# Shared expert's first gate and up product issued inside the mixer's block

**Trace summary.** How to read it: one execution, slowest core, us unless ns; L and a number is a source line. 1 busy time by engine, 2 the same in 40 slices (tenths; PEclk the granted TensorE clock), 3 DMA queues, 4 the chain that set the end, 5 groups by cost and what they waited for, 6 DMA issues and landing times. The chain is left out here.

```text
span 2131.9 us, 33562 instructions
## 1 busy us (share of the span) xinstructions
PE 1988.9 (93%) x9013; PEld 1495.5 (70%) x9013; DVE 1489.1 (70%) x2484; ACT 1301.5 (61%) x2152; POOL 404.3 (19%) x309
## 2 busy tenths in 40 slices
PE   7998898999999999999978999999999999999994
PEld 6886697667777677777746556756767767777772
DVE  3766667568887788877746137567878778788884
ACT  3544473347787778777743224336777777787874
POOL 0000230012222222222213000001222222222221
PEclk9999999899999999999988999999999999999997
DMA  6320214359999999999974110437999999999994
GB/s 194 134 79 1 69 39 175 131 179 376 367 367 355 352 358 376 370 349 363 354 227 156 54 40 1 172 123 281 354 346 368 361 340 354 365 376 369 376 365 146
DMA packets 181033, 541.72 MB, mean 254 GB/s; under 512 B 26432, under 2 KB 57568, under 8 KB 180832
## 3 DMA queue, kind: packets, MB, share of 16 engines
q1 hardware_dynamic: 150688, 460.65, 57.9%
q0 software_dynamic: 25248, 69.25, 12.9%
q10 hardware_dynamic: 5024, 10.91, 1.3%
HBM read 506.75 MB, written 54.10 MB: 263 GB/s over the span
## 5 line engine op out<-in xcount | busy, mean ns | idle before, releaser
L1830 DVE TENSOR_TENSOR gu_l<-ring,gu_h 128x1024 fp32r<-128x1024 f32 x512 | 610.8, 1221 | 86.0 <-ACT gu_h L1694 75.8
L1694 ACT CAST gu_h<-ring 128x1024 fp32r<-128x1024 f32 x512 | 523.7, 1062 | 74.8 <-DMA ring<-in_moe_w_up 56.6
L1609 PE MATMUL bank<-gu_h,xgT_l 128*128 128x512 f32 x1024 | 416.0, 406 | 0.0
L1611 PE MATMUL bank<-gu_h,xgT_h 128*128 128x512 f32 x1024 | 403.4, 394 | 0.0
L1610 PE MATMUL bank<-gu_l,xgT_h 128*128 128x512 f32 x1024 | 402.0, 393 | 0.0
L1958 POOL DMA_INDIRECT xg<-h_rows,list_idx x128 | 149.6, 1169 | 902.0 <-issue 435.9
L1661 PE MATMUL bank<-ring,hmT_f 128*128 128x512 f32 x536 | 273.4, 591 | 0.0
L1701 ACT CAST down_h<-ring 128x1024 fp32r<-128x1024 f32 x128 | 134.1, 1047 | 223.8 <-PE bank L1661 118.8
L1836 DVE TENSOR_TENSOR down_l<-ring,down_h 128x1024 fp32r<-128x1024 f32 x128 | 156.9, 1225 | 106.6 <-ACT down_h L1701 106.1
L1611 PEld LDWEIGHTS bank<-gu_h,xgT_h 128*128 128x128 f32 x1024 | 193.8, 189 | 43.6
L1977 POOL DMA_INDIRECT moe_sum<-y,out_idx x128 | 193.6, 1512 | 161.9 <-issue 153.5
(11 more groups left out here) (386 smaller groups left out, 3019.0 us busy)
## 6 DMA issues: line engine op xcount, KB each, us to landing
ring<-in_moe_w_gate SPq DMA_DIRECT2D x256, 512.0 KB
ring<-in_moe_w_up SPq DMA_DIRECT2D x256, 512.0 KB
ring<-in_moe_w_down SPq DMA_DIRECT2D x256, 512.0 KB
ring<-in_a_w_in SPq DMA_DIRECT2D x32, 512.0 KB
ring<-in_x SPq DMA_DIRECT2D x8, 512.0 KB, 6.3
ring<-in_a_w_out SPq DMA_DIRECT2D x8, 512.0 KB
moe_sum<-y ACTq DMA_DIRECT2D x8, 512.0 KB, 7.1
ring<-moe_sum SPq DMA_DIRECT2D x8, 512.0 KB, 4.8
```

The source lines that it names most:

```text
L1609: nc.tensor.matmul(out, lhsT=xl, rhs=wh, start=k == 0, stop=False)
L1611: last = nc.tensor.matmul(out, lhsT=xh, rhs=wh, start=False, stop=k == KD - 1)
L1694: nc.scalar.copy(gu_h[:, c, :, :], gate_up_cols(gate_slot, c * CH // 2, CH // 2)).then_inc(gu_hi.sem, 1)
L1830: nc.vector.tensor_tensor(gu_l[:, c, :, :], gate_up_cols(gate_slot, c * CH // 2, CH // 2), gu_h[:, c, :, :].bitcast(F32), ALU.subtract).th ...
```

**Starting point.**

- time, median of 3: 2134.94 us (2131.61 to 2135.66)
- profiled execution: 2133.7 us, span 2131.9 us
- TensorE matmul busy: 1988.9 us (93%)
- VectorE busy: 1489.1 us (70%)
- ScalarE busy: 1301.5 us (61%)
- DMA, mean over the span: 254 GB/s
- share of the chain that ended last: PE 15%, the SyncE queue 11%, DMA 5%

**Task.**

```python
h = layer_norm(DN_ALPHA * h + mix, ln1_g[layer], ln1_b[layer])
ffn = moe_ffn(h, ...)          # 64 experts, top 8 with group limiting, plus one shared expert
h = layer_norm(DN_ALPHA * h + ffn, ln2_g[layer], ln2_b[layer])

def swiglu(x, wg, wu, wd):
    return (jax.nn.silu(x @ wg) * (x @ wu)) @ wd

def moe_ffn(x, w_router, router_bias, w_gate, w_up, w_down, ws_gate, ws_up, ws_down):
    xf = x.reshape(B * L, D)
    idx, w = route(xf, w_router, router_bias)
    y = routed_experts(xf, idx, w, w_gate, w_up, w_down) + swiglu(xf, ws_gate, ws_up, ws_down).astype(F32)
```

**Modification.** The gate and up product of tile 0 leaves the start of `moe` and is issued in the mixer's block, after the router product of the third tile and ahead of the fourth tile's transposes. The waits for its weights move with it. The other three tiles stay where they are. Some semaphores of a path for overfull experts, which takes no part in these runs, are given other names.

```diff
+            def pe_shared_first(pe):
+
+                for j in range(2):
+                    unit_wait(pe, u0 + 4 + j)
+                pe.wait_ge(hT_copied.sem, hT_copied.base + 2)
+                gate_slot = slot_of(u0 + 4)
+                for k in range(KD):
+                    j, c0 = divmod(k * FE, HALF)
+                    w = ring[:, gate_slot + j, :].rearrange("p (g c) -> p g c", g=2)[:, :, c0:c0 + FE]
+                    last = nc.tensor.matmul(bank[0][:, :], lhsT=h_moe[layer][:, k, 0:P], rhs=w, start=k == 0, stop=k == KD - 1)
+                    if (k + 1) % (KD // CH_GU) == 0:
+                        last.then_inc(gu_ready.sem, 1)
+
@@ mixer_out, tensor
                     pe_router(pe, layer, TT - 2)
+                    pe_shared_first(pe)
                     pe_rows(pe, TT - 1)
                     pe_router(pe, layer, TT - 1)
@@ pe_gate_up
-                if shared:
-                    if r == 0:
-                        arrived(pe, 0)
-                        arrived(pe, 1)
-                else:
+                if not shared:
                     pe.wait_ge(xgT_copied.sem, xgT_copied.base + 2 * r + 2 + 8 * i)
@@ moe, tensor
-                    pe_gate_up(pe, 0, 0, True)
                     pe_gate_up(pe, 1, 0, True, lambda: pe_tokens_T(pe))
                     pe_hm_T(pe, 0, 0, True)
```

More of the change, by code:

```diff
@@ L1998, in moe @@
                 ov = {"own": after(x_done, 2 * TT), "lists": after(p5_ready, 2 * TT), "slots": after(p5_copied, 2 * TT), "index": after(i5_ready, 2 * TT), "column": after(t_ready, 2 * TT),
-                      "gathered": after(t_copied, 2 * TT), "slot_w": after(p6_ready, 2 * TT), "rowsT": after(p6_copied, 2 * TT), "rowsT_copied": after(i6_ready, 2 * TT), "gate_up": after(y_done64, 2 * TT),
+                      "gathered": sem("over_gathered"), "slot_w": after(p6_ready, 2 * TT), "rowsT": after(p6_copied, 2 * TT), "rowsT_copied": after(i6_ready, 2 * TT), "gate_up": after(y_done64, 2 * TT),
                       "silu": after(ktok_ready, 2 * TT), "product": after(k_scaled, 2 * TT), "hmT": after(v_scaled, 2 * TT), "hmT_copied": after(attn_masked, 2 * TT), "down": after(uw_ready, 2 * TT),
-                      "result": after(uw_copied, 2 * TT), "added": after(scan_ready, 2 * TT)}
+                      "result": after(uw_copied, 2 * TT), "added": sem("over_added"), "free": after(scan_ready, 2 * TT), "weights": after(t_copied, 2 * TT)}
             else:
@@ L2005, in moe @@
                       "product": after(hm_done, TT + E), "hmT": after(hmT_ready, TT + E), "hmT_copied": after(hmT_copied, TT + E), "down": after(down_ready, TT + E), "result": after(y_done, E), "added": after(scattered, 16 * E)}
-            ov["free"], ov["weights"] = sem(f"over_free{layer}"), sem(f"over_weights{layer}")
+                ov["free"], ov["weights"] = sem("over_free"), sem("over_weights")
             def over_passes(eng, before_pass, expert, after_pass=lambda p: None):
```

**Predicted.** The chain of waits was taken to run through TensorE in program order. Per layer, 0.9 us sooner at full clock with 1.8 us slow clock paid again made 0.9 later, about +1.8 us in all: 2136.5 us, range 2131 to 2142.

**After the run.** About level: a run takes 0.22% more time than it did.

The changed kernel takes 2138.49 us (median of 9 runs, 2136.87 to 2141.99) against 2135.11 us for the kernel before in 9 runs beside it. The ratio is 1.0022, 95% interval 1.0013 to 1.0031, which is 2.8 to 6.6 us slower. The profiled execution took 2140.23 us, its span is 2138.4 us.

A forecast was written before the change was run, and what follows sets the result against it.

The forecast's parts named there:

- the scores would start about 3.3 us later: End of the mixer's block: ScalarE's 2.08 us store copy becomes its last work, so the scores start near 1404.6.
- the fourth tile's router product would run at full clock: Mixer's block: the clock stays up, so the fourth tile's transposes and router product (2.00 us) win some 2 us back.
- TensorE would wait several microseconds for the token table and come out with its clock down: Next block: table comes near 1413.7, TensorE waits several us with half a tile done; clock probably down afterwards.
- at full clock the second tile's product would end 0.9 us sooner in each layer: Other half of tile 1 would end near 1417.4 at full clock, against 1418.33 before: 0.9 us earlier.
- 1.8 us would be paid for the slow clock: After TensorE's table wait: of the 2.9 us slow-clock cost before, an estimated 1.8 are paid again.
- each layer would so come out 0.9 us later: Entry to the experts: with the slow clock paid again, 0.9 us later; layer 0 should move like layer 1.
- the mis-sized term: Both layers' entry to the experts: layer 0 taken to move alike, giving a sum of about +1.8 us.
- the likeliest case, within 0.2%: Whole kernel: time within 0.2% of before, chance 0.64; slower by over 0.2% had 0.20.
- a clock which stays up would turn the change into a gain of 0.9 us in each layer: Rival: clock stays up across TensorE's wait, VectorE's lists keep pace; about 0.9 us gained per layer. Faster by over 0.2%: 0.16.

**Why the kernel became slower, and why the prediction was mostly right.**

The main cause: the moved product is much longer than the gap it was put in, so the routing starts later. TensorE idled 2.39 us there, and the product takes 6.9 us. So the fourth tile's transposes, its router product and its store copy all move back, and the scores, with which the routing begins, start 3.05 us later in layer 0 and 3.39 us later in layer 1 (13.22 us after the third tile's router product instead of 10.17 and 9.83).

The second part is TensorE's slow clock, which keeps it from making that up. Ahead of VectorE's token table, the result of the routing that TensorE transposes half-way through the second tile's shared product, TensorE now has 6.9 us less to do. But it can't use that: it waits 5.45 and 3.77 us for the table, and its clock is down after that wait. The second tile's remaining eight instructions took 6.41 and 5.30 us, where the kernel before took 3.60. The stretch from the scores to the list-to-slot product, for which TensorE needs VectorE's token lists, therefore still took 23.85 and 22.54 us. With only half of the product moved it took 20.84 us in both layers, 9.1 us to the table and 11.7 us for TensorE's instructions behind it at full clock. Later start and shorter stretch together make 2.89 us in layer 0 and 1.05 us in layer 1, 3.9 us in all, against a measured ratio of 1.0022 (2.8 to 6.6 us).

Both parts are shown by runs. With the full product moved and TensorE's wait filled with products whose result is not used, the scores were as late as with the change, but the eight instructions took 3.60 us and the time was 0.9997 of before (0.9987 to 1.0007): the slow clock is worth about as much as the whole loss. With only half of the product moved (eight instructions, 3.65 us) the clock was up behind the table too, but the scores were not late, and the kernel took 0.9957 of the time before (0.9945 to 0.9970). Between these two kernels the scores differ by 3.4 us in each layer, so the late scores cost more than the slow clock; a part of the difference, 1.3 us, is that the idle products ran on too long in layer 0. With the product issued a second time in the mixer's block, and nothing taken from the next block, the ratio was 1.0018 (1.0009 to 1.0028), so what the full change takes from the next block was worth nothing that can be measured in the time.

Step by step:

- That the scores would start about 3.3 us later, with ScalarE's store copy as the last work of the block: right. It was 3.39 us in layer 1. In its trace the issue of the copy's DMA ended at 1406.42 us, the router product at 1405.68, and the scores started at 1406.87. No run took the copy out of the block.
- That the fourth tile's router product would run at full clock: right, 2.00 us against 3.68.
- That TensorE would wait several microseconds for the token table and come out with its clock down: right, 3.77 us and then 5.30 us for eight instructions in layer 1, 5.45 and 6.41 us in layer 0.
- That at full clock the second tile's product would end 0.9 us sooner in each layer, that 1.8 us would be paid for the slow clock, and that each layer would so come out 0.9 us later: nearly right for layer 1, wrong for layer 0, which had been taken to move alike. In layer 1 TensorE reached the table's transposes 0.70 us sooner (22.38 us after the third tile's router product instead of 23.08) and paid 1.75 us in the transposes and the eight instructions: 1.05 us later. In layer 0 it reached them only 0.19 us sooner (22.36 instead of 22.55), mainly as the 24 instructions ahead of them had taken 12.37 us there before and not 13.21, and it paid 3.08 us: 2.89 us later. This is the mis-sized term: the sum was +1.8 us where the traces show +3.9. The time stayed in the range of 2131 to 2142, but the likeliest case, within 0.2%, was passed by a little.
- That a clock which stays up would turn the change into a gain of 0.9 us in each layer: nearly so in layer 1 of the kernel with the wait filled (0.65 us sooner), not in layer 0 (1.05 us later, with a fill that ran 1.3 us too long). With scores at 13.22 us and the stretch of 20.84 us behind them, layer 0 would have won an estimated 0.1 us (34.06 against 34.18).

On the clock, the Trainium skill ("TensorE: Matmul & The Clock Gate", Part 1: The HAM clock gate) says that the slow state is the default and that activity releases it. The rows of layer 0 agree: 0.94 and then 0.55 were granted in and after the changed kernel's 5.4 us without work, against 1.00 in every window from 398.0 to 419.8 us with half a product moved. Work did not release it at once, though: in layer 0 of the kernel before, the clock stayed at 0.50 through 5.50 us of transposes and router products in which TensorE was busy for 5.47. The same section says that the number of slow matmuls at a kernel's start differs between runs of the same kernel. The traces show the like behind the change of block: with 1.21 us without work, and the same instructions ahead, the first eight instructions of layer 0 took 3.67 us in the changed kernel and 5.37 us in the one with the wait filled.

**What to carry to other kernels.**

Work that is moved into an idle gap of an engine that works in program order delays all that stands behind it, here the start of the routing, by about what it is longer than the gap. So cut the work to about the length of the gap: half of this product gave 0.9957 where the whole gave 1.0022. The half was itself 1.2 us longer than the gap (3.65 us in 2.4), and cost the scores nothing here, as the fourth tile's router product ran faster behind it (2.00 us instead of 3.68). And see what the shortened stretch will wait for: if the engine only reaches the next dependence sooner, the gain turns into a wait, and here also into a slow clock behind it.

**What the runs showed of the hardware.**

A wait of about the same length is not always followed by a slow clock. In the kernel before, TensorE was without work for 2.40 us in layer 0, and its clock was 0.50 in the two windows after that (start to end, columns as above):

```profile
398.10:400.50 2.40, 0.02 (x1) 0.00 (x0) 2.33 (x2) 2.01 (x2) 0.00 (x0) 0.88 0.92 346
400.50:406.00 5.50, 5.47 (x24) 5.06 (x24) 0.00 (x0) 4.11 (x5) 0.00 (x0) 0.50 0.67 243
406.00:410.00 4.00, 3.54 (x4) 1.51 (x5) 2.98 (x14) 2.60 (x3) 2.10 (x3) 0.50 0.33 129
```

With half a product moved, the wait of 2.0 us in the same layer left the clock at 1.00:

```profile
414.10:416.10 2.00, 0.01 (x1) 0.02 (x1) 1.90 (x12) 0.00 (x0) 0.00 (x0) 1.00 0.00 0
416.10:419.80 3.70, 3.70 (x11) 1.74 (x12) 3.42 (x12) 0.00 (x0) 0.00 (x0) 1.00 0.00 0
```

What makes the difference was not tried. The slow clock in the kernel before is part of what half a product wins: with no gap left ahead of the fourth tile, its router product took 2.00 us instead of 3.68. Behind the change of block, after 1.2 us without work, the 16 instructions took 7.11 us in layer 0 but 8.69 us in layer 1, so a shorter wait than either of these two was followed by a slow clock once and not the other time.
